# Hybrid encoder layer on eight cores: the first slot, the turn into the feed-forward and the final norm in another order

**Trace summary.** One profiled execution on the slowest core, in us unless ns is written; L12 is line 12 of the kernel. 1 busy time (PEld: TensorE's weight loads), 2 busy tenths in 40 slices (PEclk: granted clock), 3 DMA queues, 4 the chain that ended last, 5 costly groups with the idle time before them and its releaser, 6 DMA issues.

```text
span 674.3 us, 11485 instructions; the slowest of 8 cores (670.8 to 674.4 us)
## 1 busy us (share of the span) xinstructions
PE 645.6 (96%) x4586; PEld 593.3 (88%) x4586; DVE 384.0 (57%) x661; ACT 401.2 (60%) x633; POOL 235.6 (35%) x144
## 2 busy tenths in 40 slices
PE   8989999999999999999988999899999999999994
PEld 8887999999999899999867888797899999999993
DVE  3456664556564835987478888744653333333334
ACT  5587774768585755796476877755544444444423
POOL 1002502072534352400544005026365555555550
PEclk9999999999999999999998999989999999999998
DMA  8943432436262445245502002028366656655621
GB/s 237 252 153 102 157 126 79 148 139 195 92 207 79 145 145 148 60 151 187 174 1 62 1 1 63 1 55 285 117 200 186 188 188 189 188 188 188 186 65 63
DMA packets 29156, 90.88 MB, mean 135 GB/s; under 512 B 6064, under 2 KB 8240, under 8 KB 27824
## 3 DMA queue, kind: packets, MB, share of 16 engines
q1 hardware_dynamic: 28960, 90.16, 42.6%
q10 hardware_dynamic: 144, 0.00, 0.0%
HBM read 84.91 MB, written 5.24 MB: 134 GB/s over the span
## 4 chain that ended last, share of the span: by engine, by line
PE 79%; DVE 8%; ACT 5%; DMA 5%; issue 1%; POOL 1%; SPq 0%; DVEq 0%; ACTq 0%; POOLq 0%
PE ps_gu L80 6%; PE ps_gu L82 6%; PE ps_gu L81 6%; PE ps_gate L80 5%; PE ps_gate L82 4%; PE ps_gate L81 4%; PE ps_value L80 4%; PE ps_value L82 4%; PE ps_value L81 4%; PE ps_pv L1528 3%; PE ps_t L1515 3%; PE ps_y L2243 3%; PE ps_y L2244 3%; PE ps_y L2245 3%; DVE half_max L1830 2%; DMA xT<-in_xT_slots 2%
## 5 line engine op out<-in xcount | busy, mean ns | idle before, releaser
L2065 POOL TENSOR_TENSOR gu_lo<-w_chunk,gu_hi 128x1024 fp32r<-128x1024 f32 x44 | 107.7, 2468 | 81.5 <-ACT gu_hi L2076 81.5
L80 PE MATMUL ps_gu<-hT_hi,gu_hi 128*128 128x256 f32 x352 | 98.8, 281 | 0.4 <-POOL gu_lo L2065 0.3
L82 PE MATMUL ps_gu<-hT_hi,gu_lo 128*128 128x256 f32 x352 | 98.6, 280 | 0.0
L81 PE MATMUL ps_gu<-hT_lo,gu_hi 128*128 128x256 f32 x352 | 98.5, 280 | 0.0
L461 POOL TENSOR_TENSOR w_half_lo<-w_raw,w_half_hi 128x1024 fp32r<-128x1024 f32 x20 | 50.1, 2529 | 102.8 <-ACT w_half_hi L527 102.8
L80 PE MATMUL ps_gate<-hT_hi,w_half_hi 128*128 128x256 f32 x288 | 81.3, 282 | 0.5 <-DVE hT_lo L771 0.5
L82 PE MATMUL ps_gate<-hT_hi,w_half_lo 128*128 128x256 f32 x288 | 80.9, 281 | 0.0
L81 PE MATMUL ps_gate<-hT_lo,w_half_hi 128*128 128x256 f32 x288 | 80.9, 281 | 0.0
L80 PEld LDWEIGHTS ps_gu<-hT_hi,gu_hi 128*128 128x128 f32 x352 | 66.2, 188 | 1.7 <-issue 1.0
L81 PEld LDWEIGHTS ps_gu<-hT_lo,gu_hi 128*128 128x128 f32 x352 | 66.2, 188 | 0.8
L82 PEld LDWEIGHTS ps_gu<-hT_hi,gu_lo 128*128 128x128 f32 x352 | 66.2, 188 | 0.0
(11 more groups left out here) (290 smaller groups left out, 1792.6 us busy)
## 6 DMA issues: line engine op xcount, KB each, us to landing
w_chunk<-in_w_gate_up SPq DMA_DIRECT2D x44, 512.0 KB, 4.8
w_raw<-in_w_halves SPq DMA_DIRECT2D x35, 512.0 KB, 7.0
w_chunk<-in_w_down SPq DMA_DIRECT2D x22, 512.0 KB, 4.0
x_row<-in_x_slots SPq DMA_DIRECT2D x16, 512.0 KB, 4.5
xT<-in_xT_slots SPq DMA_DIRECT2D x7, 1024.0 KB, 7.4
w_out_raw<-in_w_out SPq DMA_DIRECT2D x8, 512.0 KB, 5.1
w_raw<-in_w_i SPq DMA_DIRECT2D x4, 512.0 KB, 7.7
v_split_scratch<-v_stage SPq DMA_DIRECT2D x8, 256.0 KB, 2.2
```

The source lines that it names most:

```text
L80: nc.tensor.matmul(out, s_hi(k), m_hi(k), start=(k == 0), stop=False)
L81: nc.tensor.matmul(out, s_hi(k), m_lo(k), start=False, stop=False)
L82: last = nc.tensor.matmul(out, s_lo(k), m_hi(k), start=False, stop=(k == steps - 1))
L2065: nc.gpsimd.tensor_sub(lo, raw[i % RING][:, :], f32(hi)).then_inc(lo_pool, 1)
```

**Timings so far.**

| | before |
|---|---|
| time, median of 3 (lowest to highest) | 676.76 us (676.25 to 677.25) |
| profiled execution: time, and span of its cores | 676.31 us, 670.8 to 674.4 us |
| TensorE busy | 645.6 us, 96% |
| ScalarE, VectorE, GpSimd busy | 401.2, 384.0, 235.6 us |
| chain that ended last | PE 79%, DVE 8%, ACT 5%, DMA 5% |

**Reference program.**

```python
h = _rmsnorm(x, norm1_w)
u_q, u_ff, u_fb, u_i, u_g, a_q, a_k, a_v = split(h @ w_in)
o_hg = _hgrn2_group(...)      # two gated linear recurrences, forward and backward
o_att = _attention_group(...) # 8 heads, 2 key heads, keys and values of all 2048 rows
x = x + concat(o_hg, o_att) @ w_out
h2 = _rmsnorm(x, norm2_w)
gate, up = split(h2 @ w_gate_up)
x = x + (silu(gate) * up) @ w_down
return _rmsnorm(x, final_norm_w)
```

**Modification.** In the first slot the second and third weight chunk change places, the third chunk and the second half of x come in two pieces each, and TensorE does the first four steps of the second half of the gate columns between the second and the third piece of x; one of the two runs of filler transposes is gone. At the end of attention the copy of the second pair of the last tile stands between the last exponentials' halves. The last projection is cut in two around the turning of a normed half, and the first gate and up block goes in quarters around the last turn. In the final norm, GpSimd multiplies the second half row by the norm's weights, ScalarE scales and stores it, and VectorE scales the first half row.

```diff
@@ -228,6 @@
     xT_first, w_first = [sem(f"xT_first_columns_here{part}") for part in range(2)], sem("w_first_columns_here")
+    xT_third, w_third = sem("xT_third_columns_here"), sem("w_third_columns_here")
     hi_ready, lo_ready = sem("hT_hi_ready"), sem("hT_lo_ready")
@@ -264,6 @@
         chunks += [(kind, n, c) for c in range(KD // CHUNK_K if kind == "i" else KD // (2 * CHUNK_K))]
+    chunks[1], chunks[2] = chunks[2], chunks[1]
     STARTUP = first_chunk["half", 2]
@@ -350,7 @@
-        return len(X_PARTS) + 2 * (j - 1) + half + 1
+        return len(X_PARTS) + 1 + 2 * (j - 1) + half + 1
@@ -406,9 @@
         load_chunk(1)
-        sp.dma_start(xT[:, k_half(1), :], xT_slots[0, :, k_half(1), :]).then_inc(xT_here, 16)
-        for i in range(2, 4):
-            load_chunk(i)
+        src, _, _, steps = chunk_parts(2)
+        for part, x_part_here, w_part_here in ((2, xT_third, w_third), (3, xT_here, chunk_here[2])):
+            sp.dma_start(cut(xT, X_PARTS[part]), cut(xT_slots[0], X_PARTS[part])).then_inc(x_part_here, 16)
+            second = slice(2 * (part - 2), 2 * (part - 1))
+            sp.dma_start(raw_part(2, steps)[:, second, :], src[:, second, :]).then_inc(w_part_here, 16)
+        load_chunk(3)
         sp.dma_start(logits[:, :, :, :], lb_sets).then_inc(lb_here, 16)
@@ -605,10 @@
         round_chunk(1)
-        act.wait_ge(xT_here, 16)
-        for ks in X_PARTS[2:]:
-            round_x_part(0, ks)
-        for i in range(2, 6):
+        _, w_hi, _, steps = chunk_parts(2)
+        for part, x_part_here, w_part_here, rounded in ((2, xT_third, w_third, hi_ready), (3, xT_here, chunk_here[2], chunk_hi)):
+            act.wait_ge(x_part_here, 16)
+            round_x_part(0, X_PARTS[part])
+            act.wait_ge(w_part_here, 16)
+            second = slice(2 * (part - 2), 2 * (part - 1))
+            nc.scalar.activation(w_hi[:, second, :], raw_part(2, steps)[:, second, :], ACT.Copy).then_inc(rounded, 1)
+        for i in range(3, 6):
             round_chunk(i)
@@ -856,9 @@
         startup_remainders([1])
-        for part in range(2, 4):
-            split_x_part(0, X_PARTS[part], part + 1)
-        startup_remainders(range(2, 4))
+        _, w_hi, w_lo, steps = chunk_parts(2)
+        for part, rounded, value, split in ((2, hi_ready, 4, lo_ready), (3, chunk_hi, 3, lo_dve)):
+            split_x_part(0, X_PARTS[part], 2 * part - 1)
+            dve.wait_ge(rounded, value)
+            second = slice(2 * (part - 2), 2 * (part - 1))
+            nc.vector.tensor_sub(w_lo[:, second, :], raw_part(2, steps)[:, second, :], f32(w_hi[:, second, :])).then_inc(split, 1)
+        startup_remainders([3])
@@ -1071,16 @@
-                for part, ks in enumerate(X_PARTS):
-                    keep_busy(nc, ps_s, ident, (0, 6, 16, 0)[part])
+                for part in range(2):
+                    keep_busy(nc, ps_s, ident, 6 * part)
                     pe.wait_ge(lo_ready, part + 1)
-                    wait_remainders(pe, min(part, 2))
-                    first_products(ps_g[0], ks, half_weights)
+                    wait_remainders(pe, part)
+                    first_products(ps_g[0], X_PARTS[part], half_weights)
+                wait_remainders(pe, 2)
+                first_products(ps_g[1], range(KD)[k_half(0)], half_weights, 1)
+                pe.wait_ge(lo_ready, 4)
+                first_products(ps_g[0], X_PARTS[2], half_weights)
+                pe.wait_ge(lo_ready, 5)
+                wait_remainders(pe, 3)
+                first_products(ps_g[0], X_PARTS[3], half_weights)
                 return
             elif j == 0:
-                for part in range(2):
-                    wait_remainders(pe, 3 + part)
-                    first_products(ps_g[1], range(KD)[k_half(part)], half_weights, 1)
+                wait_remainders(pe, 4)
+                first_products(ps_g[1], range(KD)[k_half(1)], half_weights, 1)
                 return
@@ -1381,13 @@
-        def project_attention(pe, t, j):
+        def project_attention(pe, t, j, part=None):
+            middle = (EARLY_K + KD) // 2
             pe.wait_ge(mix_lo, t + 1)
-            for k in range(EARLY_K, KD):
+            for k in range(EARLY_K if part != 1 else middle, KD if part != 0 else middle):
                 wait_w_out(pe, k)
                 last = project(t, j, k)
-            last.then_inc(projected, 1)
+            if part != 0:
+                last.then_inc(projected, 1)
@@ -1761,20 @@
                         take_products(4 * t - 2 + u // 2, 2 + u // 2, fill(t - 1, 4))
-                    if u in (5, 7):
+                    if u in (5, 7) and more:
                         take_products(4 * t + u // 2 - 2, u // 2 - 2, 0 if first else fill(t, 3))
...
                         round_hi(t if u else t - 1, (u - 1) % AH, 2)
-                    final = last and u == AH - 2
-                    if more and not final:
+                    if more:
                         exponentials(U + 1, (u + 1) % AH, 0)
+                    if last and u == AH - 2:
+                        take_products(4 * t + 1, 1, fill(t, 3))
                     if turning:
                         round_hi(t if u else t - 1, (u - 1) % AH, 3)
-                    if final:
-                        exponentials(U + 1, (u + 1) % AH, 0)
                     if more:
@@ -1977,7 @@
         gated, silued, activated, act_split = (sem(n) for n in ("gated", "silued", "activated", "act_rounded_and_split"))
-        down_done, out_ready = sem("down_done"), sem("out_ready")
+        down_done, out_ready, weighted, second_ready = (sem(n) for n in ("down_done", "out_ready", "x2_weighted", "second_half_ready"))
         projected = done["projected"]
@@ -2052,9 @@
             sp.dma_start(final_row[:, :], final_norm_w.partition_broadcast(P)).then_inc(norms_here, 16)
-            for n, (t, half) in enumerate(HALVES):
-                sp.wait_ge(out_ready, n + 1)
-                sp.dma_start(out[t * P:(t + 1) * P, half_row(half)], normed[:, t, half_row(half)]).then_inc(stored, 16)
+            for t in range(OT):
+                sp.wait_ge(out_ready, t + 1)
+                sp.dma_start(out[t * P:(t + 1) * P, half_row(0)], normed[:, t, half_row(0)]).then_inc(stored, 16)
             sp.wait_ge(stored, 16 * len(HALVES))
@@ -2068,6 @@
                     remainder(i)
+            pool.wait_ge(norms_here, 32)
+            for t in range(OT):
+                pool.wait_ge(added, 2 * (OT + t) + 2)
+                nc.gpsimd.tensor_mul(normed[:, t, half_row(1)], x2[:, t, half_row(1)], final_row[:, half_row(1)]).then_inc(weighted, 1)
@@ -2078,10 @@
                 for half in range(2):
-                    act.wait_ge(added, 2 * (OT * n + t) + half + 1)
-                    wait_for(act, squared, 2 * (OT * n + t) + half - 1)
-                    nc.scalar.activation(unread[half][:, :], x2[:, t, half_row(half)], ACT.Square,
-                                         accum_out=x_total[:, n, t, half:half + 1]).then_inc(squared, 1)
+                    square(n, t, half)
+            def square(n, t, half):
+                act.wait_ge(added, 2 * (OT * n + t) + half + 1)
+                wait_for(act, squared, 2 * (OT * n + t) + half - 1)
+                nc.scalar.activation(unread[half][:, :], x2[:, t, half_row(half)], ACT.Square,
+                                     accum_out=x_total[:, n, t, half:half + 1]).then_inc(squared, 1)
+            def scale_second_half(t):
+                act.wait_ge(weighted, t + 1)
+                act.wait_ge(x_steps, inverted_at(1, t))
+                nc.scalar.activation(normed[:, t, half_row(1)], normed[:, t, half_row(1)], ACT.Copy,
+                                     scale=x_rstd[:, 1, t:t + 1]).then_inc(second_ready, 1)
+                act.wait_ge(second_ready, t + 1)
+                act.dma_start(out[t * P:(t + 1) * P, half_row(1)], normed[:, t, half_row(1)]).then_inc(stored, 16)
@@ -2099,9 @@
                 round_turned(0, half)
-            for i in gate_up_chunks(1):
-                round_chunk(i)
             for half in range(2):
+                round_chunk(gate_up_chunks(1)[half])
                 round_turned(1, half)
@@ -2119,9 @@
             nc.scalar.activation(const["unread"][:, :], const["eps"][:, :], ACT.Sqrt)
-            for t in range(OT):
-                squares(1, t)
-                norm_root(1, t)
+            squares(1, 0)
+            square(1, 1, 0)
+            norm_root(1, 0)
+            square(1, 1, 1)
+            scale_second_half(0)
+            norm_root(1, 1)
+            scale_second_half(1)
@@ -2147,9 @@
                 invert(1, t)
-                for half in range(2):
-                    nc.vector.scalar_tensor_tensor(out=normed[:, t, half_row(half)], in0=x2[:, t, half_row(half)], scalar=x_rstd[:, 1, t:t + 1],
-                                                   in1=row[:, half_row(half)], op0=ALU.mult, op1=ALU.mult).then_inc(out_ready, 1)
```

(54 more changed lines are left out.)

**Forecast.** TensorE, busy for 96% of the span, was taken to set the time. Terms 1.7 + 1.1 + 0.4 + 1.2 + 0.5 = 4.9 us off 676.8 us gave 671.9 us, between 670.0 and 674.6 us.

**Outcome.** Run time went down by 0.66%.

The changed kernel takes 672.56 us (median of 10 executions) against 677.06 us before: ratio 0.9934, 95% interval 0.9918 to 0.9950, 4.5 us less.

A forecast was written before the change was run, and what follows sets the result against it.

The forecast's parts named there:

- net wait: End of attention: the 1.51 us wait for the copy goes, the remainder comes later; 1.1 us gained.
- 0.4 us of clock: End of attention: a shorter idle may spare the clock's drop after it; 0.4 us counted of a possible 1.4 us.
- would come 0.4 us later: End of attention: remainder some 0.4 us later, since the copy and first exponential stand before its rounding.
- a possible 1.4 us: End of attention: the full amount a spared clock drop might give, of which 0.4 us was counted.
- The first slot: First slot: 24 products of the other gate columns replace sixteen filler transposes; 1.7 us gained.
- the gain stays: After the first slot: values and keys have weights with microseconds to spare, so the 1.7 us should stay.
- The start of the feed-forward: Start of feed-forward: half a projection and twelve products fill TensorE's 1.45 us wait for the last normed half; 1.2 us.
- The final norm: Tail: one of two last scalings leaves VectorE; ScalarE also issues a transfer ahead of its last root, so 0.5 us.
- the end follows the last scaling: Tail: the last two scalings take 1.41 us on VectorE; moving one to ScalarE and GpSimd was counted in the 0.5 us.
- counter-case: First slot: late x pieces, TensorE idle, 72 products at half clock, costing 7 us: 679 us; slower had chance 0.04.

**Why the prediction was right in sum and wrong in its terms.**

The forecast was 671.9 us, 4.9 us saved; measured were 672.56 us and 4.5 us. The direction was right, and three of the four places gained. Two terms were too large and one too small, and the errors cancelled: that the sum came so close is luck.

The main cause of the gain is the end of attention, forecast at 1.1 us of net wait and 0.4 us of clock. With ScalarE's new order there alone, the copy moved between the last two exponentials, the mean span (the spans of all eight cores, averaged over executions) fell by 2.67 us, and the time from 675.89 to 673.01 us. TensorE's wait of 1.51 us for that copy went entirely. The step that failed was that the remainder which TensorE awaits ahead of it would come 0.4 us later: it came 0.03 us later (wait 0.94 in place of 0.91 us), since the first exponential moved into 1.22 us in which ScalarE had been idle. And the clock was mis-sized: after waits of 0.91 and 1.51 us, 39 of 48 cores (six kernels with the old order) went from full to half clock (granted clock 1.00 and 0.50) and paid 1.2 to 2.5 us in the products behind. The mean over all 48 is 1.18 us, not 0.4 us; the forecast named a possible 1.4 us, near that, but counted under a third of it, with no row for the share. With the wait kept and ten transposes that nothing reads put into it, the stretch from those waits to the output projection took 7.8 us on all eight cores in place of 7.8 to 10.3 us: it is the idleness, not the order, that costs the clock. The Trainium skill (TensorE: Matmul & The Clock Gate, What's actually happening) says that activity releases the throttle and that the window in which it is judged runs freely, so that the moment of a change depends on the phase. The traces agree as far as they go: the same waits cost 39 of 48 cores the clock and 9 of them none; that the phase decides between them is not shown here.

The first slot was forecast at 1.7 us, the time of the filler transposes taken out, since what follows "should" have its operands early. Its new order alone gave 0.50 us in the mean span and nothing in the time (676.20 us against 675.89 us). The step that failed is that the gain stays. TensorE was 1.9 us earlier at the first products of the values (mean of cores), 1.2 us at the second slot's gates and 0.7 us at the spreading of that slot's norm row: its waits for operands on the way, 0.8 us with the old order, were 1.5 us with the new one. The slack was read from one core, the slowest, which had waited 4.7 us for its first x; on it TensorE waited for nothing from there to that spreading, while the other seven waited 0.8 to 3.6 us. Between 8 and 36 us the DMA engines are busy for 0.91 to 0.98 of the time (eight cores of the kernel before). With only half of each x row loaded in the first two slots, 1.05 MB less, the new order's gain no longer shrank along the way, and it was 0.94 us in the mean span, 1.5 standard errors above the 0.50 us. That points to late transfers as part of the cause; it does not show it, and the rest stays open. The new order of the weight chunks, the smaller pieces and the dropped filler were not measured apart.

The start of the feed-forward was forecast at 1.2 us. The stretch from the first turn of a normed half to the spreading of the norm's row became 1.35 us shorter (12.19 to 10.84 us), and this part alone gave 1.11 us in the mean span (674.90 us against 675.89 us): right.

The final norm was forecast at 0.5 us, from a scaling of 0.7 us taken off VectorE. The last scaling does end 0.7 us earlier, but from TensorE's last product to the end it took 9.20 us before and 9.14 us after. The step that failed is that the end follows the last scaling: it follows the last two stores, which together keep the DMA engines busy for 1.5 us from the moment the first of them flows, and the half row for that first one is ready only 0.1 us earlier. That ScalarE issues two of the stores is not the cause: with SyncE issuing all four it took 9.24 us. The Trainium skill (DMA: Bandwidth & Descriptors, Issuing engines are not separate DMA queues) says that transfers run on the same engines and interleave whoever starts them; the traces agree, as the last store's bytes end 6.8 to 7.0 us after the last product in all three kernels.

The parts alone, 2.67, 0.50, 1.11 and none from the final norm, make 4.28 us in the mean span. The whole change has a mean span of 668.10 us, 3.9 and 4.5 us under the 672.02 and 672.63 us of the kernel before on two chips. In the time of the slowest core the three parts give 2.9, -0.3 and 1.0 us, 3.6 of the 4.5 us; the intervals of their ratios, 0.6 to 1.0 us either way, cover the rest. A slower kernel by late x pieces and a lost clock, the forecast's counter-case at 679 us, did not come about.

**What to carry to other kernels.**

Read a wait's price from the clock behind it on all cores, not only from its own length: a wait of 1.5 us cost 2.7 us here on the mean core. Where the start is fed by transfers that keep the DMA engines full, dropping TensorE's filler can move most of the wait to later operands, as it did here (1.9 us gained, 0.5 us left), and the slack of later operands must be read from the cores that got their first data early. At the end of a kernel, look at when the last store's bytes flow before speeding up what makes them.

**What was not expected of the hardware.**

Two waits of 0.91 and 1.51 us, with four transposes of 0.63 us between them, were enough for half clock on most cores (39 of 48) and not on the others, in kernels whose code there is the same. And in one execution of the kernel before, the first product of a core started between 7.8 and 12.6 us after the start of its span, 2.6 to 3.5 us after its first x had landed (5.0 to 10.0 us).
